# Hybrid decoder layer on one core: the down-projection's product block runs one weight piece later

### What is the reference?

```python
h = rmsnorm(x, g_pre_ffn[l])
up = causal_dwconv(h @ w_up[l], w_fconv[l], b_fconv[l])
gate, val = jnp.split(up, 2, axis=-1)
x = x + rmsnorm((jax.nn.gelu(gate, approximate=True) * val) @ w_down[l], g_post_ffn[l])
# D_MODEL 2048, D_FF 5632, w_up 2048 x 11264, w_down 5632 x 2048
```

### Which lines change?

On both ScalarE and VectorE the two places in a pass where the products are taken out move by one piece: from behind the preparation of pieces 12 and 24 to behind that of pieces 13 and 25. Piece 13 is prepared in front of the first call then, together with the sums that belong to piece 14's successor, and piece 25 (the second piece of the next up-projection) in front of the second. `plain_out(1)` follows the second call directly.

```diff
@@ -1622,7 +1622,7 @@
                             first_high(c)
                         else:
                             made_high(c)
-                        if c in (12, 24):
+                        if c in (13, 25):
                             q1_keep(c // 24)
                 else:
                     rounds(act, dn, dn_round, last_apart=True)
```

### Where does the old version spend its time?

How to read it: one execution, slowest core, us unless ns; L and a number is a source line. 1 busy time by engine, 2 the same in 40 slices (tenths; PEclk the granted TensorE clock), 3 DMA queues, 4 the chain that set the end, 5 groups by cost and what they waited for, 6 DMA issues and landing times. The chain is left out here.

```text
span 1734.9 us, 25073 instructions
## 1 busy us (share of the span) xinstructions
PE 1718.5 (99%) x8920; PEld 1460.8 (84%) x8920; DVE 1227.8 (71%) x1533; ACT 948.3 (55%) x1203; POOL 172.9 (10%) x207
## 2 busy tenths in 40 slices
PE   9999999999999999999999999999999999999998
PEld 7888888888888888888888888887888887788887
DVE  7766665466788874455566677778977778977766
ACT  7655655443666763344456665555455555445553
POOL 0012210000334520000000000110001110000000
PEclk9999999999999999999999999999999999999999
DMA  9644456566566565556555375545655544575552
GB/s 340 200 139 155 157 197 232 191 237 196 156 194 187 173 241 192 192 182 245 196 179 173 130 243 193 181 157 174 229 191 183 193 169 148 201 261 190 193 212 103
DMA packets 218654, 334.30 MB, mean 193 GB/s; under 512 B 5728, under 2 KB 162016, under 8 KB 215008
## 3 DMA queue, kind: packets, MB, share of 16 engines
q1 hardware_dynamic: 212672, 318.53, 54.8%
q10 hardware_dynamic: 5920, 14.94, 2.3%
HBM read 329.25 MB, written 4.19 MB: 192 GB/s over the span
## 5 line engine op out<-in xcount | busy, mean ns | idle before, releaser
L1681 DVE TENSOR_TENSOR wsp<-raw,wsp 128x2048 fp32r<-128x2048 f32 (+2 forms) x303 | 672.6, 2236 | 251.0 <-ACT wsp L1144 244.8
L1144 ACT ACTIVATE wsp<-raw 128x2048 fp32r<-128x2048 f32 (+2 forms) x288 | 529.0, 1852 | 189.7 <-PE ps L600 182.3
L537 PE MATMUL ps<-asp,wsp 128*128 128x512 f32 x3064 | 542.4, 339 | 0.0
L537 PEld LDWEIGHTS ps<-asp,wsp 128*128 128x128 f32 x3064 | 469.7, 188 | 70.2 <-issue 0.2
L600 PE MATMUL ps<-wsp,hsp 128*128 128x512 f32 x1908 | 437.6, 390 | 0.9 <-DVE wsp L1681 0.9
L600 PEld LDWEIGHTS ps<-wsp,hsp 128*128 128x128 f32 x1908 | 357.5, 188 | 76.1 <-DVE wsp L1681 2.1
L537 PE MATMUL ps<-hsp,wsp 128*128 128x512 f32 (+1 forms) x1936 | 349.7, 340 | 0.0
L537 PEld LDWEIGHTS ps<-hsp,wsp 128*128 128x128 f32 x1936 | 297.5, 188 | 42.9
L600 PE MATMUL ps<-wsp,asp 128*128 128x512 f32 x768 | 175.6, 389 | 0.0
L1155 ACT ACTIVATE cr<-ps 128x256 f32<-128x256 f32 x185 | 69.3, 380 | 192.7 <-PE ps L537 173.6
L600 PEld LDWEIGHTS ps<-wsp,asp 128*128 128x128 f32 x768 | 143.9, 188 | 29.8
(11 more groups left out here) (292 smaller groups left out, 1230.3 us busy)
## 6 DMA issues: line engine op xcount, KB each, us to landing
raw<-in_w_up SPq DMA_DIRECT2D x88, 1024.0 KB, 5.3
raw<-in_w_in SPq DMA_DIRECT2D x64, 1024.0 KB, 5.4
raw<-in_w_down SPq DMA_DIRECT2D x44, 1024.0 KB, 4.9
raw<-in_w_in SPq DMA_DIRECT2D x32, 768.0 KB, 4.4
raw<-in_w_o_mla SPq DMA_DIRECT2D x16, 1024.0 KB, 5.1
raw<-in_w_o_lru SPq DMA_DIRECT2D x16, 1024.0 KB, 5.1
raw<-in_w_out SPq DMA_DIRECT2D x16, 1024.0 KB, 5.0
raw<-in_w_ukv SPq DMA_DIRECT2D x8, 1024.0 KB, 5.5
```

The lines of the kernel that those rows point to most:

```text
L537: mm = pe.matmul(ps[:, bank, 0:w], lhs(part, k), x[:, 0:w], start=(f and part == 0), stop=(l and n == 1))
L1144: act.activation(wsp[:, p0 % SLOTS, 0, 0:n], raw[:, p0 % SLOTS, 0:n], ACT.Copy).then_inc(hi_done, 1)
L1681: dve.tensor_tensor(wsp[:, slot, 1, 0:n], raw[:, slot, 0:n], wsp[:, slot, 0, 0:n].bitcast(F32), ALU.subtract).then_inc(lo_done, 1)
```

### What were the times without the change?

| what | value |
|---|---|
| time, median of 3 runs | 1736.83 us (1736.7 to 1738.2) |
| profiled execution, its own time | 1736.7 us |
| its span in the trace | 1734.9 us |
| TensorE matmul busy | 1718.5 us, 99% |
| VectorE busy | 1227.8 us, 71% |
| ScalarE busy | 948.3 us, 55% |
| TensorE wait at L1016 for VectorE L2306 | 4.7 us, 2 times |
| TensorE wait at L1016 for VectorE L1681 | 1.8 us, 4 times |

### What did the forecast say?

The prediction took a nearly gapless TensorE, with VectorE as co-limit, to bound the two down-projection passes. It put 2.4 us on each, 4.8 us in sum, taken as 4.4 us: 1741.2 us, range 1738.3 to 1743.2.

### Did it help?

Slower: a run takes 0.72% more time than it did.

The kernel became slower: 1749.6 us median (1748.9 to 1750.33, 4 runs) against 1736.95 us (1736.7 to 1738.2, 4 runs), 12.65 us more; the ratio is 1.0072, 95% interval 1.0054 to 1.0089. The profiled execution took 1748.99 us, its span is 1747.2 us.

A forecast was written before the change was run, and what follows sets the result against it.

The forecast's parts named there:

- the release at the end of a pass: Product banks for the next up-projection: release moves from 1525.27 to about 1528.9 in the second pass, past 1.2 us slack.
- VectorE would idle 1.9 us for the next piece: First place, first pass: VectorE reaches the next piece's sum before it lands, idles about 1.9 us, and stays late.
- estimates of 1.9 and 1 us: VectorE's idle time for the next piece's landing at the first place, in the first and the second pass.
- co-limit: Down-projection passes that form products: VectorE works without gaps and limits the kernel beside a nearly gapless TensorE.
- the wait of 0.28 us: Near the end of the second pass, TensorE already waits this long for VectorE's low part: it is only just gapless.
- The carried lateness and the end of the pass: Next up-projection, second pass: 2.3 us low part, 0.3 us high part and 1 us carried make TensorE 2.4 us late.
- 2.4 us on each pass: TensorE's late start on the next up-projection, estimated for the second pass and taken the same for the first.
- the 4.8 us: Sum of both passes' late up-projection starts; taken as 4.4 us because part may be absorbed.
- The way to the other side: Later products remove TensorE's 0.28 us waits, landing wait stays within slack: about 1736.3 us; chance of faster 0.04.

### Why was the prediction wrong?

The direction was right, the size was not: 1741.2 us was forecast, with 1743.2 as the upper bound, and the measured 1749.6 us lies outside. The direction owes little to the terms of the forecast: most of the loss arose at a place that it did not look at.

**The main cause: the release in the middle of a pass.** Each of the two down-projection passes that the change touches has two halves of 12 weight pieces. The first piece of a pass's second half writes into the four PSUM banks that hold the first half's products, so TensorE waits until VectorE has taken the products out (`products_out`, here called the block). By moving the block behind the preparation of piece 13, the change put three things in front of it: the wait until piece 14 has landed, the sums of weight blocks that VectorE makes from piece 14, and the 2.29 us in which it makes the low part of piece 13. Before, the release of the banks came 1.7 us ahead of TensorE in the first pass (1215.10 against 1216.8 us) and 1.2 us in the second; counted from the start of the piece that TensorE works on before it, it now comes 6.4 and 5.5 us later, so TensorE waits 4.69 and 4.29 us. With only the call in the middle of a pass moved, the kernel lost 11.6 us (1748.85 against 1737.29 us); with that call moved behind the landing and the first sum, but ahead of the low part and the last sums, it lost 2.2 us (1739.45 us).

**The step that failed.** The prediction counted the release at the end of a pass, where the next up-projection needs the banks, but left out the same release in the middle. For the call in the middle it reasoned only that VectorE would idle 1.9 us for the next piece and carry that lateness to the end of the pass. The idle time came about as forecast (1.62 us in the first pass, 0.75 in the second, against estimates of 1.9 and 1 us; for the 1 us it named no row). But its cost came through a wait for banks in the middle of the pass, and that wait also has the work behind the idle time in it.

Two of its readings of the kernel before were off as well. VectorE was called a co-limit that works without gaps, but it idles 0.38 us in front of its runs of three low parts and is busy for 71% of the span. And the second pass was put at 1475 to 1526 us, but its seven-product scheme starts on TensorE at 1451.13 us, so the wait of 0.28 us at 1505.93 us, "near the end", lies more than 20 us before the next up-projection.

**The second term that was missing: the clock.** Where TensorE waited 4.7 and 4.3 us, the granted clock fell from 1.00 to 0.50, that is from 2.4 to 1.2 GHz, and the 48 matmuls behind the wait took 13.89 and 12.76 us. With extra matmuls put into the wait the clock stayed at 1.00, the same blocks took 11.18 and 11.20 us, and the kernel took 1746.46 us. That is 3.1 us less than without them and not 4.6, in part because the release came 0.2 and 0.5 us later in that run. From start to start, the blocks of the changed kernel take 13.73 and 12.60 us against 10.88 us before, so 4.6 us of the loss are the clock and 9.0 us the idle time; 1.35 us came back in the second pass, whose remainder went from 31.57 to 30.22 us. Together that is 12.2 of the 12.65 us. The Trainium skill, in "TensorE: Matmul & The Clock Gate", Part 1, describes an idle state at half the pulses that activity lifts; the 0.50 behind the waits, the 1.00 with the extra matmuls, and the return to 1.00 while the 48 matmuls ran agree with it.

**The carried lateness and the end of the pass.** The prediction put 2.4 us on each pass from VectorE's lateness and from the low part that now stands in front of the second product block. With only the call at the end of a pass moved, the kernel lost 2.4 us in all (1739.65 against 1737.29 us), with waits of 0.5 and 1.7 us at the start of the up-projection, so of the 4.8 us that the forecast summed up for the two passes, half is real where nothing is carried over from the middle. In the full change these waits are nearly gone: in the first pass the next up-projection starts without a wait, in the second 0.3 us late. VectorE goes on working while TensorE stands still, and behind the slow block it is ahead: there it waits 4.11 and 2.52 us for high parts, which ScalarE can write only when TensorE has used the slots. So no lateness is carried to the end of the pass.

**The way to the other side.** The forecast's alternative was that the products hold the low parts back, so that running them later removes small waits of TensorE. Two waits of 0.30 and 0.28 us for low parts in the second half of the second pass did go away, and the pass behind the slow block became 1.35 us shorter. But this came with TensorE's stop in the middle, and it is about a tenth of the loss. Where the stop was only 0.65 us long, with the products taken out ahead of the low part, two waits of 0.33 and 0.30 us were there again.

### What carries over to other kernels?

When a block that drains PSUM is moved, list every wait on the semaphore that it raises, and for each the time at which TensorE arrives there; the release that comes soonest after the block counts first. Price the new place by all that stands in front of it, waits for transfers included, not by the length of the moved block. And where the result is an idle TensorE, look at the granted clock behind it: here the clock added half as much again to the idle time.

### What was not expected of the hardware?

The clock did not fall at every wait, and the length of the wait alone does not say at which. Waits of 1.36 us (products taken out ahead of the low part) and 1.72 us (only the call at the end of a pass moved) left it alone: the granted clock behind both was 1.00, and the 48 matmuls behind the first took 11.13 us. In the kernel before, TensorE waits 2.36 and 2.38 us where the seven-product scheme starts in the two passes (1183.88 and 1451.13 us). Behind the first of these waits the clock stayed at 1.00; behind the second it was 0.50 from 1452 to 1455 us, and the first 18 matmuls behind that wait kept TensorE 5.9 us, from 1451.13 to 1457.04 us, where 18 matmuls of the same two kinds take 4.1 us later in the pass (1469.04 to 1473.12 us). In the first pass of the changed kernel the clock was down before TensorE started again, and 5.2 us later still at 0.50; in the second pass it was at 1.00 until after the restart and was then at 0.50 in the stretch from 1497.0 to 1500.3 us. Two waits of nearly equal length (4.69 and 4.29 us) thus cost 2.85 and 1.72 us on top. And with only the call in the middle moved, the longest wait of all, 5.03 us, had a shorter block of 48 matmuls behind it (13.05 us) than the 4.69 us wait (13.89 us).
